# A decoder layer on eight cores: the wide input-projection blocks in four full token tiles with fp32 sample rows, modulation rows turned by transpositions, biases added by VectorE

## The chip, the cores and the metric

The kernel runs on the 8 NeuronCores of one Trainium2 chip, each core with the same program and its own part of the tokens. Nothing is exchanged between cores. The metric is the device time in microseconds of the slowest core.

## The reference, cut to what matters

One layer of a hybrid decoder: 512 prompt tokens and 8 sequences of 4 sample tokens, model width 2048.

```python
mod = jnp.dot(jax.nn.silu(c), w_ada[l]) + b_ada[l]          # 6 x 2048 per condition
sh1, sc1, g1, sh2, sc2, g2 = jnp.split(mod[:, None, :], N_MOD, axis=-1)
h = rmsnorm(x, g_mix[l]) * (1 + sc1) + sh1
z = jnp.dot(h, w_in[l])
zq, zk, zv, zu, gq, gk, gv, gg, ga = jnp.split(z, split_idx, axis=-1)
...   # window attention (q, k, v), pooling (u), gated linear attention (gq, gk, gv, ga), gate gg
x = x + g1 * jnp.dot(mix, w_out[l])
h2 = rmsnorm(x, g_ffn[l]) * (1 + sc2) + sh2
gate, up = jnp.split(jnp.dot(h2, w_gu[l]), 2, axis=-1)
x = x + g2 * jnp.dot(jax.nn.silu(gate) * up, w_down[l])
```

The gated linear attention carries a state over all prompt tokens, so gk, ga and gv are needed for every earlier token and not for a core's own tokens alone.

## The kernel before

A core owns 64 prompt tokens and one sample sequence of 4 tokens (`ROWS_N` = 68 rows). It reads all weights and computes everything for its own rows. For the earlier tokens (`PRIOR` = 448 columns) it computes only the columns gk, ga and gv, 1552 in all. These are the four **wide** blocks of 388 columns.

**Panels.** The weights come as 568 panels, in the order that `stream()` writes (`PANELS`). A panel holds 256 rows of one block's columns: 128 partitions by 1024 fp32 (512 KB), and 388 KB in a wide block. SyncE issues one transfer per panel into a ring of `RAW` = 9 buffers `RW`, and before each it waits until the panel nine places back is used. Two kinds of panel follow:

- A **modulation** panel (`ada_panel`, line 1110) is multiplied in fp32 with the two condition rows. It acts on pairs of panels: four matmuls, each in its own group of 32 array columns, run side by side, and then both panels count as used. A block has 8 panels. At its end ScalarE copies the four partial rows from PSUM to `RWS`. For sc1, sh1, sc2 and sh2 TensorE then multiplies the copy with a selecting matrix (`turn`, line 1206), which sums the four parts and turns the rows into columns, and VectorE adds the bias. For g1 and g2 one matmul brings the bias row and another spreads the sums over 68 rows (`spread`, lines 1214 and 1216).
- A **weight** panel is split in two halves. ScalarE rounds it to `WH` (line 546), VectorE subtracts to get the rest `WL` (line 800, written over the raw panel), both `AHEAD` = 4 panels early. TensorE then runs three passes (lines 1160, 1161, 1162: high by high, low by high, high by low) for every token tile and each of the panel's two slices of 128 rows. Each fp32r pass streams the panel's columns once.

A wide panel has five token tiles: the own 68 rows from `HOH` and `HOL`, three tiles of 128 and one that streams 68 for 64 kept rows, out of `HH` and `HL`. That is 5 x 2 x 3 = 30 matmuls of 388 columns. Whatever the rows of a tile, the columns streamed are the same.

**Order.** The first nine modulation blocks come first, since h needs sc1 and sh1. The eight panels of `wide0` are placed singly between them, two for each of the four groups of features in which h becomes ready (`h_rows`, `h_parts`). `stream()` then mixes kvu, wide1 to wide3, gq and q with the other modulation blocks so that counted array columns and bytes advance together. `SIDE_AT` ties small steps (turns, spreads, the gate and state matmuls of the linear attention, attention itself) to panels. After wide3 comes a chain of such steps (`gaT`, `z0` to `z4`, `ln`, `b`, `br1` to `br4`, `A`, `S0`) between the panels of gq and q, then gg0, gg1, the output projection, and the FFN with 256 panels of 512 KB.

Each engine runs its list in the order of panels. ScalarE's list has, at panel n, first the rounding of panel n + 4, then the copy of a finished modulation block or of a finished weight block out of PSUM:

```python
for n, (b, i) in enumerate(PANELS):
    if n + AHEAD < N_PANELS and n + AHEAD not in BESIDE_H2:
        hi(n + AHEAD)
    if n == LAST[b]:
        rows(b) if is_ada(b) else evacuate(b, n)
```

So where panel n ends a modulation block and panel n + 4 (or n + 3, one step earlier) is a weight panel, the copy to `RWS` stands behind the landing of that panel.

## Time and profile before

| what | value |
|---|---|
| time, median of 2 runs | 1047.18 us (1045.59 to 1048.78) |
| the profiled execution, its own time | 1054.3 us |
| its span on the slowest core (core 4) | 1052.5 us |
| spans of the eight cores | 1036.6 to 1052.5 us |
| TensorE busy | 929.0 us (88%) |
| VectorE, ScalarE busy | 540.9 us, 478.8 us |
| HBM read | 299.21 MB, 286 GB/s over the span |
| chain that ended last | TensorE 61%, DMA 24%, ScalarE 6%, VectorE 5% |

In the page's strip of 40 slices each digit is the busy share of 26.3 us in tenths. The first six slices are the modulation blocks with wide0, the slices up to the 15th the wide blocks with more modulation blocks, slices 16 to 21 the linear attention and the attention, the last 16 the FFN. The shares of the DMA engines and the GB/s beside the TensorE digits tell which of the two is behind.

### The profile page before, as it was taken

To read this page: it belongs to the slowest core of one execution; us is meant where nothing else is said; L and a number is where in the kernel's file an instruction comes from. 1 tells how busy PE (TensorE), PEld (TensorE's weight loads), DVE (VectorE), ACT (ScalarE), POOL (GpSimd) and SP (SyncE) were. 2 spreads that over 40 slices of the span, in tenths; PEclk is the share of its full clock that TensorE was granted. 3 is DMA by queue.
4 is the path that set the end of the run, shared out by engine and by line. 5 is a ranking of instruction groups with operands and counts; after the bars stand their busy time and mean duration, and the time that the engine had idled before them with its cause. 6 is when DMAs were issued, how large, how long until landed. Compare 5 with 4: busy or idle time off the path is not lost.

```text
span 1052.5 us, 11499 instructions; the slowest of 8 cores (1036.6 to 1052.5 us)
## 1 busy us (share of the span) xinstructions
PE 929.0 (88%) x4473; PEld 543.7 (52%) x4473; DVE 540.9 (51%) x585; ACT 478.8 (45%) x581; POOL 44.6 (4%) x47
## 2 busy tenths in 40 slices
PE   1966788999899997999989979989999999989896
PEld 0433456766676763335555635544555455445553
DVE  0252223411111112625347867877888787777875
ACT  1211113411212114624435647767766676666764
POOL 1100000000000003000002400000000000000000
PEclk9968888999999998798878969999999999999998
DMA  9899987998899999877348959999999999999994
GB/s 278 275 310 297 290 258 208 310 291 264 279 296 316 291 277 299 280 278 240 99 142 281 336 184 305 342 325 332 335 329 341 325 343 322 337 331 328 323 328 147
DMA packets 84716, 301.85 MB, mean 287 GB/s; under 512 B 9860, under 2 KB 10145, under 8 KB 84592
## 3 DMA queue, kind: packets, MB, share of 16 engines
q1 hardware_dynamic: 83030, 296.87, 86.7%
q0 software_dynamic: 1344, 4.01, 1.4%
q8 instruction: 36, 0.59, 0.2%
q10 hardware_dynamic: 288, 0.23, 0.1%
q14 instruction: 18, 0.15, 0.1%
HBM read 299.21 MB, written 1.93 MB: 286 GB/s over the span
## 4 chain that ended last, share of the span: by engine, by line
PE 61%; DMA 24%; ACT 6%; DVE 5%; issue 3%; SPq 0%; ACTq 0%; DVEq 0%
DMA RW<-in_weights 24%; PE PB L1160 15%; PE PB L1162 14%; PE PB L1161 14%; PE PB L1110 7%; ACT WH L546 3%; DVE WL L800 3%; PE PB L1206 1%; PE PB L1170 1%; PE PB L1216 1%; PE PB L1344 1%; PE PB L1214 1%; PE PB L1355 1%; ACT RWS L549 1%; PE PB L1224 1%
## 5 line engine op out<-in xcount | busy, mean ns | idle before, releaser
L800 DVE TENSOR_TENSOR WL<-RW,WH 128x1024 fp32r<-128x1024 f32 (+2 forms) x370 | 443.6, 1213 | 304.1 <-ACT WH L546 300.1
L546 ACT ACTIVATE WH<-RW 128x1024 fp32r<-128x1024 f32 (+2 forms) x376 | 384.5, 1031 | 324.1 <-DMA RW<-in_weights 319.5
L1160 PE MATMUL PB<-WH,H2H 128*68 128x512 f32 x352 | 143.1, 407 | 15.1 <-DVE WL L800 11.2
L1162 PE MATMUL PB<-WL,H2H 128*68 128x512 f32 x352 | 139.5, 396 | 0.0
L1161 PE MATMUL PB<-WH,H2L 128*68 128x512 f32 x352 | 139.3, 396 | 0.0
L1110 PE MATMUL PB<-RW,CS 128*32 128x512 f32 x768 | 106.5, 656 | 12.4 <-DMA RW<-in_weights 12.4
L1160 PE MATMUL PB<-WH,HH 128*128 128x388 f32 (+2 forms) x272 | 93.0, 342 | 0.0
L1161 PE MATMUL PB<-WH,HL 128*128 128x388 f32 (+2 forms) x272 | 92.8, 341 | 0.0
L1162 PE MATMUL PB<-WL,HH 128*128 128x388 f32 (+2 forms) x272 | 92.5, 340 | 0.0
L1160 PEld LDWEIGHTS PB<-WH,H2H 128*68 128x68 f32 x352 | 48.9, 139 | 68.3 <-DVE WL L800 37.0
L1160 PE MATMUL PB<-WH,AH 128*68 128x512 f32 x176 | 71.5, 406 | 11.3 <-DVE WL L800 11.0
L1160 PE MATMUL PB<-WH,HOH 128*68 128x388 f32 (+2 forms) x160 | 67.6, 422 | 12.6 <-DVE WL L800 12.5
L1161 PE MATMUL PB<-WH,AL 128*68 128x512 f32 x176 | 70.4, 400 | 0.0
L1162 PE MATMUL PB<-WL,AH 128*68 128x512 f32 x176 | 70.4, 400 | 0.0
L1162 PEld LDWEIGHTS PB<-WL,H2H 128*68 128x68 f32 x352 | 48.9, 139 | 33.1 <-issue 1.0
L1162 PE MATMUL PB<-WL,HOH 128*68 128x388 f32 (+2 forms) x160 | 63.5, 397 | 0.0
L1161 PE MATMUL PB<-WH,HOL 128*68 128x388 f32 (+2 forms) x160 | 63.2, 395 | 0.0
L1161 PEld LDWEIGHTS PB<-WH,H2L 128*68 128x68 f32 x352 | 49.2, 140 | 25.4 <-issue 1.2
L1160 PEld LDWEIGHTS PB<-WH,HOH 128*68 128x68 f32 (+1 forms) x160 | 24.2, 151 | 65.6 <-issue 33.0
L1160 PEld LDWEIGHTS PB<-WH,HH 128*128 128x128 f32 (+1 forms) x272 | 49.4, 182 | 2.9
L1161 PEld LDWEIGHTS PB<-WH,HL 128*128 128x128 f32 (+1 forms) x272 | 49.3, 181 | 2.5
L1162 PEld LDWEIGHTS PB<-WL,HH 128*128 128x128 f32 (+1 forms) x272 | 49.0, 180 | 2.4
(217 smaller groups left out, 740.0 us busy)
## 6 DMA issues: line engine op xcount, KB each, us to landing
RW<-in_weights SPq DMA_DIRECT2D x520, 512.0 KB, 8.7
RW<-in_weights SPq DMA_DIRECT2D x32, 388.0 KB, 7.6
RW<-in_weights SPq DMA_DIRECT2D x16, 384.0 KB, 7.6
XP<-in_x_t SPq DMA_DIRECT2D x4, 896.0 KB, 13.5
XO<-in_x_own_t SPq DMA_DIRECT2D x1, 664.0 KB, 6.0
SS<-in_gla_state POOLq DMA_DIRECT2D x1, 512.0 KB, 12.1
XTK<-in_x_own POOLq DMA_DIRECT2D x1, 512.0 KB, 4.7
out_gla_prompt<-S POOLq DMA_DIRECT2D x1, 512.0 KB, 5.0
```

The source lines that it names most:

```text
L546: a.activation(WH[s % HIS][:, 0:w], RW[n % RAW][:, 0:w], ACT.Copy).then_inc(S["w_hi"], 1)
L549: return a.activation(out, src, func, **kw).then_inc(S[sem], 1)
L800: d.tensor_tensor(WL[n % RAW][:, 0:w], RW[n % RAW][:, 0:w], WH[s % HIS][:, 0:w].bitcast(F32), ALU.subtract)\
L1110: mm = e.matmul(PB[32 * j:32 * j + 32, ADA_BANK, :], CS[:, PK * (i - 1) + j, :], RW[at][:, NB * (j % PK):NB * (j % PK) + NB], start=(i == ...
L1160: e.matmul(out, h[:, k, cols], wh, start=first, stop=False)
L1161: e.matmul(out, l[:, k, cols], wh, start=False, stop=False)
L1162: mm = e.matmul(out, h[:, k, cols], wl, start=False, stop=last)
L1170: e.matmul(acc_bank(("ss", 0))[:, 0:PRIOR], cst("ones"), SQ[k % 4][:, :], start=(k == 0), stop=(k == KT - 1))
L1206: mm = e.matmul(out[:, 2 * f:2 * f + 2], RWS[:, P * f:P * f + P], cst("sel"), start=True, stop=True)
L1214: e.matmul(out, cst("ones")[0:1, 0:ROWS_N], bias, start=True, stop=False)
L1216: done(e.matmul(out, cst("spread"), RWS[:, :], start=False, stop=True))
L1224: mm = e.transpose(out[:, ROWS_N * f:ROWS_N * f + ROWS_N], src[:, P * f:P * f + P], ident[0:ROWS_N, 0:ROWS_N])
```

## The change

- The own 64 prompt rows are put behind the 448 prior ones in `HH` and `HL`, which makes 512 columns and four token tiles of 128. A wide panel has 24 matmuls in three passes. `W` is filled by six copies in place of five.
- The 4 sample rows are computed from the raw fp32 panel: `HS` holds h of the sample rows in 4 of 32 columns, and for each pair of wide panels `sample` issues four fp32 matmuls side by side, as `ada_panel` does. At the end of a wide block ScalarE copies the four parts to `WS`, TensorE sums them with `FD` (`fold`), and ScalarE copies the result to the sample rows of `W[0]`. `gaT0` waits for the last of these.
- The raw panel must live until `sample`, so the low half of a wide panel goes to one of three new buffers `WX`. Both panels of a pair count as used only behind the second's `sample`.
- Wide panels stand in pairs in `stream()`, and its count of array columns for them is smaller.
- `turn` transposes the four 128-column pieces of `RWS` and VectorE sums the four parts and then adds the bias. `spread` is one matmul and VectorE adds the bias, which now comes as 68 rows in two transfers (557 KB for each of g1 and g2) and not as one row.

```diff
-TILES = ((PRIOR, ROWS_N, ROWS_N), (320, P, P), (192, P, P), (64, P, P), (0, ROWS_N, 64))
+TILES = ((PRIOR, ROWS_N, ROWS_N), (320, P, P), (256, P, P), (128, P, P), (0, P, P))
 N_PRIOR = len(TILES) - 1
+HELD = (slice(0, ROWS_N), slice(64, P), slice(0, P), slice(0, P), slice(0, P))
+SAMPLE = 4
...
-        if group >= 0 and at in places:
-            out.append(("wide0", 4 // PK * group + places.index(at)))
+        if group >= 0 and at == places:
+            out += [("wide0", 4 // PK * group), ("wide0", 4 // PK * group + 1)]
...
+    work = [((x,), 0) for x in whole("kvu0", "kvu1")] + [((x, y), 0) for x, y in zip(wide[::2], wide[1::2])]
...
+for _k, _b in enumerate(WIDE):
+    beside(LAST[_b] + (2 if _k < 3 else 0), f"fold{_k}")
...
+    WX = [sb(f"WX{i}", [P, PK * WIDE_W], F32R) for i in range(N_WX)]
+    HS = sb("HS", [P, KT, 32])
+    WS = sb("WS", [P, WIDE_W])
+    FD = sb("FD", [P, DEC_T])
...
+    def low(n):
+        if n in WIDE_PANELS:
+            return WX[WIDE_PANELS.index(n) % N_WX]
+        return WL[n % RAW]
...
-                sp.dma_start(G1[0:1, :], ins["b_g1"][0:1, :]).then_inc(S["b_g1_in"], 16)
+                for r in ROW_PARTS:
+                    sp.dma_start(G1[r, :], ins["b_g1"][r, :]).then_inc(S["b_g1_in"], 16)
...
+                    if t == SAMPLE:
+                        if y:
+                            side_done(a, f"fold{y - 1}")
+                        copy(WS[:, :], src, "acc_act")
+                    elif t == 0:
+                        a.activation(W[0][0:OWN_P, x], src[P - OWN_P:P, :], ACT.Copy)
+                        copy(W[1][HELD[1], x], src[0:P - OWN_P, :], "acc_act")
+                    else:
+                        copy(W[t + 1][:, x], src, "acc_act")
...
+            a.activation(HH[:, k, PRIOR:NH], XO[:, k, 0:OWN_P], ACT.Copy)
...
+            if n in WIDE_PANELS[N_WX:]:
+                panel_done(d, WIDE_PANELS[WIDE_PANELS.index(n) - N_WX])
...
-            d.tensor_tensor(out, side_bank(f"turn{x}")[:, 0:8].rearrange("p (f s) -> p f s", s=2),
-                            CN[:, b0:b0 + 4].unsqueeze(2).broadcast_to([P, 4, 2]), ALU.add).then_inc(S["side_dve"], 1)
+            parts = side_bank(f"turn{x}").rearrange("p (f j q) -> p f q j", f=4, j=4)[:, :, 0:2, :]
+            d.tensor_reduce(out, parts, AX_X, ALU.add).then_inc(S["side_dve"], 1)
+            d.wait_ge(*side_sem(f"turn{x}"))
+            d.tensor_tensor(out, out, CN[:, b0:b0 + 4].unsqueeze(2).broadcast_to([P, 4, 2]), ALU.add)\
+                .then_inc(S["mod_added"], 1)
...
-            d.tensor_scalar(out, side_bank(f"spread{x}")[0:ROWS_N, :], 1.0, None, ALU.mult).then_inc(S["side_dve"], 1)
+            d.wait_ge(S[f"b_{m}_in"], 32)
+            d.tensor_tensor(out, side_bank(f"spread{x}")[0:ROWS_N, :], out, ALU.add).then_inc(S["side_dve"], 1)
...
+            d.tensor_scalar(HS[:, k, 0:DEC_T], XO[:, k, OWN_P:ROWS_N], 1.0, None, ALU.mult).then_inc(S["h_sample"], 1)
...
+                    d.tensor_tensor(HL[:, k, PRIOR:NH], XO[:, k, 0:OWN_P], HH[:, k, PRIOR:NH].bitcast(F32), ALU.subtract)\
+                        .then_inc(S["h_sample"], 1)
+                    d.wait_ge(S["h_sample"], 2 * g + 2)
...
+            if b in WIDE:
+                at = P * (3 - t)
...
+        def sample(n, b, i):
+            for j in range(4):
+                at = n_of(b, i - 1 + j // PK) % RAW
+                mm = e.matmul(acc_bank((b, SAMPLE))[32 * j:32 * j + 32, 0:WIDE_W], HS[:, PK * (i - 1) + j, :],
+                              RW[at][:, WIDE_W * (j % PK):WIDE_W * (j % PK) + WIDE_W], start=(i == 1),
+                              stop=(i == panels_of(b) - 1))
+                if j % PK == PK - 1:
+                    mm.then_inc(S["used"], 1)
...
+                if b in WIDE and t == SAMPLE:
+                    if i % 2:
+                        sample(n, b, i)
+                    return
...
-                mm = e.matmul(out[:, 2 * f:2 * f + 2], RWS[:, P * f:P * f + P], cst("sel"), start=True, stop=True)
+                mm = e.transpose(out[:, P * f:P * f + P], RWS[:, P * f:P * f + P], ident)
...
-            m, g = ADA[x].split(".")
-            bias = (G1 if m == "g1" else G2)[0:1, NB * int(g):NB * int(g) + NB]
             out = bank(f"spread{x}", ROWS_N)
-            e.wait_ge(S[f"b_{m}_in"], 16)
-            e.matmul(out, cst("ones")[0:1, 0:ROWS_N], bias, start=True, stop=False)
             e.wait_ge(S["ada_rows"], x + 1)
-            done(e.matmul(out, cst("spread"), RWS[:, :], start=False, stop=True))
+            done(e.matmul(out, cst("spread"), RWS[:, :], start=True, stop=True))
 
         def turn_rows(step, src, wait=None):
...
+            e.wait_ge(*side_sem("fold3"))
...
+        def fold(x):
+            out = bank(f"fold{x}")
+            e.wait_ge(*acc_sem(WIDE[x], SAMPLE))
+            e.wait_ge(S["fold_made"], 1)
+            done(e.matmul(out[OWN_P:ROWS_N, 0:WIDE_W], FD[:, :], WS[:, :], start=True, stop=True))
```

The diff says little of the order. TensorE around the first wide panels before: the last matmuls of `wide0`'s first panel (HH and HL are h's halves, WH and WL the panel's, RW a raw panel, CS the condition), two modulation pairs, and the first of the next wide panel.

```order
L1160 MATMUL PB<-WH_67,HH 68x388
L1161 MATMUL PB<-WH_67,HL 68x388
L1162 MATMUL PB<-WL_66,HH 68x388
L1110 MATMUL PB<-RW_49,CS 32x512 x2
L1110 MATMUL PB<-RW_50,CS 32x512 x2
L1110 MATMUL PB<-RW_51,CS 32x512 x2
L1110 MATMUL PB<-RW_52,CS 32x512 x2
L1160 MATMUL PB<-WH_68,HOH 68x388
L1161 MATMUL PB<-WH_68,HOL 68x388
```

The same place in the changed kernel: the last matmuls of `wide0`'s second panel (WX is the low half), the fp32 sample matmuls over both raw panels, then three modulation pairs and the transpositions.

```order
L1238 MATMUL PB<-WH_68,HH 128x388
L1239 MATMUL PB<-WH_68,HL 128x388
L1240 MATMUL PB<-WX_105,HH 128x388
L1198 MATMUL PB<-RW_57,HS 32x388 x2
L1198 MATMUL PB<-RW_49,HS 32x388 x2
L1170 MATMUL PB<-RW_50,CS 32x512 x2
L1170 MATMUL PB<-RW_51,CS 32x512 x2
L1170 MATMUL PB<-RW_52,CS 32x512 x2
L1170 MATMUL PB<-RW_53,CS 32x512 x2
L1170 MATMUL PB<-RW_54,CS 32x512 x2
L1170 MATMUL PB<-RW_55,CS 32x512 x2
L1284 MATMUL PB<-CN,RWS 128x128 x4
```

Two wide panels now stand back to back, and the buffers RW_57 and RW_49 are both held until the sample matmuls.

ScalarE at the same place before: the rounding of `wide0`'s first panel, the copy of block sc1.1, the rounding of the second wide panel, the copy of sh1.1.

```order
L546 ACTIVATE WH_67<-RW_57 128x776
L549 ACTIVATE RWS<-PB 128x512
L546 ACTIVATE WH_68<-RW_53 128x776
L549 ACTIVATE RWS<-PB 128x512
L607 ACTIVATE HOH<-XO 128x332
```

ScalarE there in the changed kernel.

```order
L574 ACTIVATE WH_67<-RW_57 128x776
L574 ACTIVATE WH_68<-RW_49 128x776
L577 ACTIVATE RWS<-PB 128x512 x2
L645 ACTIVATE HOH<-XO 128x332
L646 ACTIVATE HH<-XO 128x4x64
```

The copy of sc1.1, for which the transposition waits, now stands behind the rounding of two wide panels and not of one.

TensorE at the end of wide3 in the changed kernel: the last sample matmuls, the fold, the transpositions of ga (`gaT`), and the modulation pairs ahead of gq. Before, the fold was not there and two pairs, not three, stood ahead of gq.

```order
L1198 MATMUL PB<-RW_50,HS 32x388 x2
L1325 MATMUL PB<-WS,FD 4x388
L1317 MATMUL PB<-CN,W_94 16x64
L1317 MATMUL PB<-CN,W_88 16x68
L1317 MATMUL PB<-CN,W_97 16x128
L1317 MATMUL PB<-CN,W_96 16x128
L1317 MATMUL PB<-CN,W_95 16x128
L1305 MATMUL PB<-CN,KVU_85 128x128
L1306 MATMUL PB<-CN,KVU_84 128x68
L1170 MATMUL PB<-RW_51,CS 32x512 x2
L1170 MATMUL PB<-RW_52,CS 32x512 x2
```

Wide3 ends at panel 199 of 568 in place of 209: ten modulation panels that stood ahead of it now stand between the panels of gq and q. Panel 252 (gg0) and all after it are where they were.

## Rows read from the trace of the kernel before

**Rows 1.** Windows by stage, core 4: microseconds, busy and count of each engine, clock, DMA

```profile
0.00:70.00 70.00, 37.06 (x188) 17.29 (x192) 19.80 (x27) 14.27 (x21) 8.66 (x14) 0.88 0.90 287
70.00:175.00 105.00, 82.68 (x472) 54.12 (x468) 26.59 (x57) 17.72 (x24) 0.00 (x0) 0.83 0.88 276
205.00:398.00 193.00, 185.11 (x1131) 132.60 (x1128) 25.85 (x38) 30.17 (x46) 0.00 (x0) 0.99 0.92 289
398.00:480.00 82.00, 71.30 (x281) 26.98 (x282) 34.86 (x38) 40.12 (x59) 9.79 (x18) 0.88 0.89 286
480.00:560.00 80.00, 76.52 (x343) 41.09 (x342) 33.66 (x51) 33.29 (x66) 4.59 (x5) 0.81 0.49 151
620.00:1052.00 432.00, 395.05 (x1640) 218.33 (x1640) 336.71 (x312) 292.41 (x305) 3.80 (x3) 0.97 0.94 312
```

**Rows 2.** Waits of SyncE's queue, 205 to 398 us: total, times, longest

```profile
SPq L463 <- PE PB L1162: 109.5, 24, 6.2
SPq L463 <- PE PB L1110: 36.4, 31, 3.4
```

**Rows 3.** Timeline of TensorE: start, duration, instruction, count, [idle before <-releaser]

```profile
142.73 1.92 PE L1110 MATMUL PB<-RW,CS 128*32 128x512 f32 x16
144.58 0.39 PE L1160 MATMUL PB<-WH,HOH 128*68 128x388 f32 x1
...
298.12 0.34 PE L1162 MATMUL PB<-WL,HH 128*128 128x388 f32 x1
298.30 0.34 PE L1160 MATMUL PB<-WH,HH 128*128 128x388 f32 x1
```

**Rows 4.** Timeline: a spread, a turn, and the step behind wide3

```profile
232.92 1.07 PE L1214 MATMUL PB<-G,CN 1*68 1x512 f32 x2
233.92 1.07 PE L1216 MATMUL PB<-RWS,CN 128*68 128x512 f32 x2
...
269.74 1.02 PE L1206 MATMUL PB<-CN,RWS 128*128 128x2 f32 x8 [2.40 <-ACT RWS L549]
270.69 1.06 PE L1110 MATMUL PB<-RW,CS 128*32 128x512 f32 x8
...
397.81 2.00 ACT L549 ACTIVATE W<-PB 68x388 f32<-68x388 f32 x5 [7.63 <-PE PB L1162]
399.96 0.80 PE L1241 MATMUL PB<-CN,W 128*16 128x128 f32 x5 [2.19 <-ACT W L549]
```

**Rows 5.** Timeline of one cycle of the first stage, wide0's third panel at its end

```profile
71.70 0.59 PE L1160 MATMUL PB<-WH,HOH 128*68 128x388 f32 x1
...
93.58 1.06 PE L1110 MATMUL PB<-RW,CS 128*32 128x512 f32 x8 [2.37 <-DMA RW<-in_weights]
98.40 0.85 ACT L546 ACTIVATE WH<-RW 128x776 fp32r<-128x776 f32 x1 [5.61 <-DMA RW<-in_weights]
99.15 0.58 ACT L549 ACTIVATE RWS<-PB 128x512 f32<-128x512 f32 x1
99.88 1.84 PE L1206 MATMUL PB<-CN,RWS 128*128 128x2 f32 x8 [5.23 <-ACT RWS L549]
101.65 1.93 PE L1110 MATMUL PB<-RW,CS 128*32 128x512 f32 x8
103.51 0.59 PE L1160 MATMUL PB<-WH,HOH 128*68 128x388 f32 x1
```

**Rows 6.** Transfers of line 463 from issue to landing, 70 to 175, then 205 to 398

```profile
DMA to landing us min/median/max: 3.3/8.5/13.5
DMA to landing us min/median/max: 3.5/7.1/10.7
```

**Rows 7.** Chain of waits, 397 to 480 us: start, duration, what; then late transfers' landing

```profile
401.15 1.92 PE PB L1110 x16
403.50 15.57 DMA RW<-in_weights
...
SS<-in_gla_state POOLq DMA_DIRECT2D x1, 512.0 KB, 12.1
```

**Rows 8.** Timeline of TensorE, the last matmul of kvu1 and the first of wide1

```profile
204.23 0.33 PE L1162 MATMUL PB<-WL,HOH 128*83 128x384 f32 x1
204.43 0.40 PE L1160 MATMUL PB<-WH,HOH 128*68 128x388 f32 x1
```

More of the change, by code:

```diff
@@ L33 @@
 NX = SEQ + DEC_T
+NH = PRIOR + OWN_P
 WIN, HD, KVH, GRP = 128, 64, 2, 4
@@ L239 @@
 RAW, HIS, AHEAD = 9, 6, 4
+N_WX = 3
+WIDE_PANELS = [n for n, (b, _) in enumerate(PANELS) if b in WIDE]
 BESIDE_H2 = [AT["gate0", k] for k in range(AHEAD - COVER, AHEAD)]
@@ L437, in side_sem, with added @@
         return S[e], v
+    def added(x):
+        return S["mod_added"], sum(not b.startswith("g") for b in ADA[:x + 1])
     def side_of_ada(x):
@@ L623, in by_head, with folded @@
             return x[:, 0:4 * n].rearrange("p (h t) -> p h t", t=n)
+        def folded(x):
+            step = f"fold{x}"
+            read(step, (W[0][OWN_P:ROWS_N, WIDE_W * x:WIDE_W * x + WIDE_W], side_bank(step)[OWN_P:ROWS_N, 0:WIDE_W]))
         def gate_in(x):
-            step, c = f"gaT{x}", (slice(320, NX), slice(0, 320))[x]
+            step, c = f"gaT{x}", (slice(384, NX), slice(0, 384))[x]
             a.wait_ge(S["ga_ones"], 1)
@@ L731, in act_hi @@
             copy(AH[:, k, :], by_head(bank(step)), "act_hi")
-        side = {
+        side = {f"fold{x}": lambda x=x: folded(x) for x in range(len(WIDE))}
+        side |= {
             "gaT0": lambda: gate_in(0), "gaT1": lambda: gate_in(1),
@@ L839, in h_rows @@
             d.wait_ge(S["mod_done"], g + 1)
-            d.wait_ge(*side_sem(f"turn{2 * g + 1}"))
+            d.wait_ge(*added(2 * g + 1))
             d.wait_ge(S["xn"], 2 * g + 2)
@@ L1371, in gla_out @@
             done(mm)
-        side = {
+        side = {f"fold{x}": lambda x=x: fold(x) for x in range(len(WIDE))}
+        side |= {
             "gaT0": lambda: gate_in(0), "gaT1": lambda: gate_in(1), "kT": keys_turned, "qT": lambda: turn_rows("qT", Q, acc_sem("q")), "pd": pool_diff, "py": pool_out,
```

135 lines of the change are left out of this document (77 added, 58 removed).

## The prediction

> **What bounds the kernel now.** I read the windows by stage first. They are to show which of TensorE and the transfers is behind. In the FFN the DMA share is 0.94 over 432 us, at 312 GB/s, with the clock at 0.97 [rows 1]; it is bound by transfers, and the change leaves it as it is, so what happens earlier moves its start and nothing else. From 480 to 560 us the share is 0.49 and TensorE is busy for 76.5 of 80 us [rows 1]: the attention's small steps bind, the ring is full, and this too is unchanged. The change acts on three stretches before that. From 205 to 398 us TensorE is busy for 185 of 193 us at a clock of 0.99, while the transfers have a share of 0.92 [rows 1]. The waits of SyncE's queue then show why the transfers are not at 1.00: for 109.5 us, 24 times, the queue waits for a wide panel's last matmul to free a buffer [rows 2]. TensorE binds here, and the transfers have only 8% left. From 0 to 175 us neither is full (TensorE 82.7 of 105 us from 70 on, share 0.88, clock 0.83 [rows 1]); there the timeline shows a cycle. From 398 to 480 us the chain of waits shows the linear attention's steps with one transfer of 15.57 us in it [rows 7].
>
> The profiled execution took 1054.3 us for a span of 1052.5 us. It is 7.1 us above the median of 1047.18 us. I sum against its own time and carry the difference over to the median. A change under 2%, 21 us, is about what can't be told from none.
>
> **TensorE's work.**
> - Removed: 6 matmuls in each of 32 wide panels. They follow each other by 298.30 - 298.12 = 0.18 us [rows 3]: 192 x 0.18 = 34.6 us.
> - Added, sample matmuls: two modulation pairs of 512 columns take 144.58 - 142.73 = 1.85 us [rows 3], so one of 388 columns takes 0.925 x 388/512 = 0.70 us. For 16 pairs 11.2 us.
> - Added, folds: one fp32 matmul of 512 columns takes 233.92 - 232.92 = 1.00 us [rows 4], a fold so 0.76 us; four are 3.0 us.
> - Spreads: the bias matmul goes, 8 x 1.00 = 8.0 us [rows 4].
> - Turns: eight records in 270.69 - 269.74 = 0.95 us before; five transpositions took 0.80 us [rows 4], so four take 0.64 us. 16 x 0.3 = 5 us saved. VectorE gets one small operation more in each, hidden behind the modulation panels that follow, except where `wide0` waits for h.
>
> In sum 34.6 + 8.0 + 5 - 11.2 - 3.0 = 33 us less work. How much of it comes out at the end is another question.
>
> **First stage, to 205 us: 4 us longer.** The cycle runs from 71.70 to 103.51 us, 31.8 us: a wide panel, modulation pairs, the second wide panel, pairs that wait for transfers (2.37 us), then the landing of the next wide panel at 98.40 us, its rounding 0.85 us, the copy to RWS 0.58 us, the turn 1.84 us, a pair 1.93 us [rows 5]. Now two wide panels must land and be rounded before that copy: one more transfer of 397 KB, 1.3 us at 312 GB/s [rows 1], and 0.75 us of rounding, +2.0 us. The turn gets 0.6 us shorter at this clock. The buffers: the ring's tenth panel was issued after one wide panel, 30 x 0.18 = 5.4 us at full clock, and is now issued after the pair, 48 x 0.18 + 0.70 = 9.3 us; its landing comes up to 3.9 us later, but the panels behind it are no longer held by the second wide one. Between 0 and 3.9 us I take 0.6, since a whole run of transfers still fits behind it. So +2 us in each of two cycles and +1.4 us in the first. The last pair saves 12 x 0.18 - 0.70 = 1.5 us; spread 8 saves 1.0; fold 0 costs 0.76 us and a wait, as five copies out of PSUM took 2.00 us [rows 4], six take 2.4, and one pair of 0.93 us hides a part: +2.2. The sum is +5.1, and I take 4, as the saved work of the three earlier pairs hides some. Bounds: -5 (all of this stage's saved work counts) to +13 (the full 3.9 us in each cycle).
>
> **Wide1 to wide3: 13 us shorter.** 24 panels: -24 x 6 x 0.18 = -25.9; 12 sample groups +8.4; two folds with their waits +4.4; three spreads -3.0; seven turns -2.1. Sum -18.2 us. Against it stands the ring. A transfer alone took 3.5 us from issue to landing at least, 7.1 in the median [rows 6]. When a pair ends, seven panels are loaded at best and two buffers come free. Five of the eleven runs of modulation panels between pairs are eight long, so the next wide panel is issued only then and needs 3.5 us, 0.85 for rounding and about 1.0 for the low half, against 3.7 us of modulation work; at three places a turn or spread also stands behind such a landing. That is 0 to 3 us at each of five places, 0 to 15 in all; I take 5. The three buffers WX cost nothing: with runs of six or more panels between pairs, the panel three places back in that list has long been used when VectorE comes to it. Ten modulation panels leave this stretch and enter the next, 5.5 us with a turn in each, zero in sum.
>
> **398 to 480 us: 3 us longer.** Fold 3 and its copies stand ahead of gaT: before, TensorE waited 2.19 us for five copies [rows 4]; now six copies, the fold, one more copy: +1.5 us. Three spreads save 3.0. The ten moved panels are 5.2 MB, 18 us of transfer at the 286 GB/s of this stretch, which has a share of 0.89 and so 9 us free; late loads by POOL are queued there too (12.1 us for one of 512 KB) [rows 1, 7]. Bounds 0 and 18 us; I take 4.5, as TensorE has its own work to do meanwhile. Sum +3.
>
> The bias rows are 1.1 MB, 3.5 us of transfers at 312 GB/s, half of it in the first stage; I count 0.5 us. Nothing else is on the path.
>
> Sum: +4 - 13 + 3 + 0.5 = -5.5 us, 1049 us for the profiled execution and **1042 us** for the median.
>
> **The rivals.**
> - *TensorE's saving comes through.* No cost from the ring, none from moved transfers: first stage -3, then -18.2, then -1.5 (fold 3 less spreads): 23 us, 1024 us. For it: TensorE's 185 of 193 us, and that even after it the 289 x 0.193 = 55.8 MB of the stretch would take 179 us at 312 GB/s [rows 1]. Against it: the 109.5 us of the queue's waits, which pairs make longer.
> - *Slower: the held pair lets TensorE wait, and the clock falls.* Place: the run behind each wide pair. Before, an idle time of 5.23 us was followed by a turn of 1.84 us, one of 2.40 us by the same turn in 1.02 us [rows 4, 5]: the first at 1.2 GHz, the second at 2.4. The price of one fall is 0.8 + 0.9 us and some 1.2 us in the first wide matmuls, 2.9 us. With the full 13 us in the first stage, -18.2 + 15 + 5 x 2.9 = +11 in the second, +4 in the third, it is 28 us slower, 1075 us; with half of the falls and of the first stage's cost 1062. It decides when waits behind a pair come near 5 us rather than 2.4. The Trainium skill ("TensorE: Matmul & The Clock Gate", section "HAM oscillation — how this bites in real kernels") says that waits for transfers between bursts of matmuls drop the clock again and again. By that rule the forecast of waits of 1 to 3 us is safe or not as they add up with the copy to RWS; the trace agrees at 5.23 us.
> - *The moved transfers bind.* From 398 to 480 us the 18 us of added transfers count with only their free 9 us taken off, and the first stage gives +7: 8 us slower, 1055 us.
>
> **How the numbers follow.** Forecast 0.48 (1032 to 1053), first rival 0.25, second 0.13, third 0.14. The range is 1024 to 1064: it leaves out the lower part of the first rival and the upper part of the second. Faster by over 2% (below 1026): 0.17 of the first rival and 0.02 of the forecast. Slower by over 2% (above 1068): 0.07 of the second and 0.01 of the third.
>
> **What would show it.** Matmuls that still follow each other by 0.18 us, and sample groups of 0.70 us: else the work is mis-sized. The start of wide1's first matmul about 4 us later than before [rows 8]. The end of wide3 at about 384 us, ten panels earlier in the list. SyncE's waits for the sample matmuls, fewer but longer, up to 10 us. Waits of TensorE for VectorE's low half or for RWS behind runs of eight; with none of them the first rival holds. A clock under 0.95 in the windows of wide1 to wide3 speaks for the second. A DMA share of 0.97 and more behind wide3, with TensorE idle, speaks for the third. From gg0 on each duration should be as before. If the FFN takes longer or shorter, the whole argument fails.

## The result, and the profile after

The changed kernel took **1081.68 us** in the median of 11 runs (1075.72 to 1109.94), the kernel before 1048.07 us in 10 runs beside them (1045.12 to 1057.76). The ratio is **1.0301**, with a 95% interval of 1.0265 to 1.0337: 3% slower, where 1042 us and no change were forecast. In some executions the cores of one die ran at a lower clock and took some per cent longer; they count in the medians of this document and not in its ratios and intervals. The profiled execution took 1077.21 us, 22.9 us more than the one of before.

The page of the changed kernel: the span, TensorE's row of part 1, the strips of the granted clock, the DMA share and the GB/s, and the chain that ended last.

```profile
span 1075.4 us, 11311 instructions; the slowest of 8 cores (1057.2 to 1075.4 us)
...
PE 902.3 (84%) x4337; PEld 523.9 (49%) x4337; DVE 546.6 (51%) x610; ACT 484.8 (45%) x593; POOL 45.8 (4%) x48
...
PEclk9966777999899997888996998999999999999999
DMA  9888778876677877989634996999999999999994
GB/s 279 278 288 262 215 231 257 273 295 208 241 251 268 292 237 250 325 296 310 228 111 163 315 350 226 334 325 341 321 337 336 332 334 332 327 343 316 331 330 180
...
PE 57%; DMA 27%; ACT 5%; DVE 5%; issue 4%; SPq 1%; ACTq 0%; DVEq 0%
```

TensorE is busy 902.3 us in place of 929.0, so the work did get less. In the slices from the third to the 15th the DMA share is 6 to 8, with 208 to 295 GB/s. The chain gives 27% to transfers, before 24%.

The windows by stage on core 2, the slowest (columns as in [rows 1]). The ends are those of `wide0`, of kvu1 (the start of wide1), of wide3, of q and of gg1.

```profile
70.00:186.00 116.00, 79.25 (x428) 47.63 (x428) 27.30 (x67) 16.45 (x24) 0.00 (x0) 0.73 0.78 244
219.00:420.00 201.00, 165.71 (x1008) 121.42 (x1006) 27.13 (x44) 30.64 (x48) 0.00 (x0) 0.94 0.74 256
420.00:515.00 95.00, 77.33 (x319) 28.48 (x319) 35.92 (x41) 43.57 (x62) 9.78 (x18) 0.84 0.92 302
515.00:588.00 73.00, 69.54 (x336) 39.03 (x338) 31.94 (x48) 29.34 (x61) 4.60 (x5) 0.87 0.48 154
642.00:1075.00 433.00, 393.76 (x1658) 219.71 (x1658) 341.37 (x319) 294.20 (x309) 4.34 (x4) 0.98 0.94 315
```

Against [rows 1] the main row is the second. The stretch of wide1 to wide3 had TensorE busy for 185 of 193 us and a share of 0.92. Now TensorE is busy for 166 of 201 us and the share is 0.74. **Neither is full any more.** The clock fell from 0.99 to 0.94 here and from 0.83 to 0.73 in the first stage. In the FFN the share, the rate and TensorE's busy time are as they were.

What TensorE waited for in that stretch after (total, times, longest), and then what the kernel before waited for from 205 to 398 us:

```profile
PE PB L1290 <- ACT RWS L577: 11.6, 3, 7.0
PE PB L1238 <- DVE WX L845: 9.4, 4, 3.1
PE PB L1284 <- ACT RWS L577: 5.8, 4, 3.3
PE PB L1170 <- DMA RW<-in_weights: 4.4, 2, 2.7
PE PB L1325 <- issue: 4.0, 2, 2.0
```

```profile
PE PB L1206 <- ACT RWS L549: 4.9, 4, 2.4
PE PB L1160 <- DVE WL L800: 2.0, 1, 2.0
PE PB L1214 <- issue: 0.8, 1, 0.8
```

7.7 us of waits became 35.2 us. That is 27.5 us more idle time against 19.4 us less busy time, and the stretch is 8 us longer although ten modulation panels left it. The waits for ScalarE's copy to RWS and for VectorE's low half are in the main waits for transfers too: both engines stand behind a wide panel that has not landed.

The queue of SyncE in the same stretch, after:

```profile
SPq L490 <- PE PB L1198: 115.6, 12, 13.5
SPq L490 <- PE PB L1170: 39.6, 25, 9.5
```

Before, the total was the same and its pieces were short: 109.5 us in 24 waits, the longest 6.2 us [rows 2]. Now there are 12 waits, for the sample matmuls, up to 13.5 us.

**The first stage, waits.** What TensorE waited for from 70 us to the start of wide1, after and then before:

```profile
PE PB L1170 <- DMA RW<-in_weights: 20.8, 11, 3.0
PE PB L1284 <- ACT RWS L577: 15.1, 5, 7.0
```

```profile
PE PB L1206 <- ACT RWS L549: 12.5, 5, 5.2
PE PB L1110 <- DMA RW<-in_weights: 6.0, 4, 2.4
```

Most of what came on top are direct waits for modulation panels, 20.8 us in place of 6.0.

**One cycle of the first stage.** The timeline from the end of `wide0`'s first pair, answering to [rows 5] (start, duration, instruction, count, idle before and its releaser):

```profile
82.19 2.76 PE L1170 MATMUL PB<-RW,CS 128*32 128x512 f32 x24
...
85.78 0.63 PE L1284 MATMUL PB<-CN,RWS 128*128 128x128 f32 x4 [0.83 <-ACT RWS L577]
87.18 1.06 PE L1170 MATMUL PB<-RW,CS 128*32 128x512 f32 x8 [0.77 <-DMA RW<-in_weights]
...
90.57 1.39 PE L1170 MATMUL PB<-RW,CS 128*32 128x512 f32 x8 [2.32 <-DMA RW<-in_weights]
94.26 1.93 PE L1170 MATMUL PB<-RW,CS 128*32 128x512 f32 x8 [2.30 <-DMA RW<-in_weights]
97.95 1.94 PE L1170 MATMUL PB<-RW,CS 128*32 128x512 f32 x8 [1.76 <-DMA RW<-in_weights]
102.66 0.85 ACT L574 ACTIVATE WH<-RW 128x776 fp32r<-128x776 f32 x1 [11.73 <-DMA RW<-in_weights]
104.05 0.85 ACT L574 ACTIVATE WH<-RW 128x776 fp32r<-128x776 f32 x1 [0.55 <-DMA RW<-in_weights]
104.81 0.58 ACT L577 ACTIVATE RWS<-PB 128x512 f32<-128x512 f32 x1
105.53 1.09 PE L1284 MATMUL PB<-CN,RWS 128*128 128x128 f32 x4 [5.65 <-ACT RWS L577]
106.55 1.94 PE L1170 MATMUL PB<-RW,CS 128*32 128x512 f32 x8
108.41 0.69 PE L1238 MATMUL PB<-WH,HH 128*128 128x388 f32 x1
108.90 0.53 PE L1239 MATMUL PB<-WH,HL 128*128 128x388 f32 x1
109.23 0.52 PE L1240 MATMUL PB<-WX,HH 128*128 128x388 f32 x1
```

Four of TensorE's modulation steps now wait for their panels, 0.8 to 2.3 us each, where one did before. Then come two landings and two roundings ahead of the copy to RWS, and 5.65 us of idle time. After it the transpositions take 1.09 us, where they took 0.63 us at 85.78, and the first ten or so matmuls of the pair follow each other by 0.33 us and not by 0.18: the clock is at 1.2 GHz.

Why the modulation panels come late is seen in the strip of GB/s. First the changed kernel from 108 to 132 us, each number 0.6 us; the pair with its sample matmuls runs from 108.41 to 119.39 us. Then the kernel before from 103 to 127 us, around the single panel that starts at 103.51 us.

```profile
GB/s 355 382 376 307 348 212 266 335 389 266 137 27 0 0 0 0 0 0 0 0 0 0 61 102 171 389 341 355 341 341 321 164 150 246 239 287 348 300 280 314
```

```profile
GB/s 292 255 307 301 374 396 430 430 348 178 55 27 61 253 307 321 294 287 225 307 369 253 287 212 232 355 198 307 355 362 300 382 253 198 294 307 273 374 332 304
```

For ten slices, **6 us, nothing is transferred**, since the ring is full and both wide panels' buffers are held. Before, the rate only fell to 27 to 61 GB/s for 1.8 us. When the pair ends at 119.39 us, two buffers are given back and the next transfer needs 5.4 us from issue to landing, as the trace gives for the one issued at 119.6 us. (The last 1.6 us of the gap are behind that issue, before its first bytes move.) Modulation panels in the meantime are used faster than they land, and each pair of them is waited for.

**Behind wide3.** The timeline at its end, answering to the last two of [rows 4], and the transfer that stands in the chain there:

```profile
422.20 0.52 ACT L577 ACTIVATE WS<-PB 128x388 f32<-128x388 f32 x1
422.82 1.45 PE L1325 MATMUL PB<-WS,FD 128*4 128x388 f32 x2 [2.85 <-issue]
...
424.31 0.48 ACT L655 ACTIVATE W<-PB 4x388 f32<-4x388 f32 x1 [1.59 <-PE PB L1325]
424.94 1.11 PE L1317 MATMUL PB<-CN,W 64*16 64x64 f32 x5 [0.67 <-ACT W L655]
```

```profile
430.97 14.71 DMA RW<-in_weights
```

From the last sample matmul (419.11 + 0.86 us) to gaT it is 5.0 us, before 2.2 us [rows 4].

**All eight cores.** The slowest core of one trace need not be like the slowest of another. So here are the means over the cores of each profiled execution, in us, cut at the last matmul of kvu1 and the last weight matmul of wide3. The experiments are described below.

| | before | the change | e5 | e13 | e9 | e12 |
|---|---|---|---|---|---|---|
| to the end of kvu1 | 202.0 | 213.1 | 211.8 | 209.5 | 201.7 | 199.4 |
| wide1 to wide3 | 194.3 | 199.6 | 187.6 | 188.5 | 182.8 | 182.2 |
| behind wide3 | 646.5 | 654.4 | 659.9 | 658.1 | 650.0 | 654.1 |
| sum | 1042.8 | 1067.0 | 1059.3 | 1056.1 | 1034.6 | 1035.7 |

The change lost 11 us in the first stage, 5 in the wide stretch and 8 behind it, where 5.5 us of work had moved in.

### The profile page after: what moved, and what is told of

It reads as the page before. It is cut to its first block, busy times and chain, and to the rows that moved or that the text cites. A ratio compares the mean times of both kernels' runs of the same rounds, so it can differ in the third digit from the quotient of the medians.

```text
span 1075.4 us, 11311 instructions; the slowest of 8 cores (1057.2 to 1075.4 us)
## 1 busy us (share of the span) xinstructions
PE 902.3 (84%) x4337; PEld 523.9 (49%) x4337; DVE 546.6 (51%) x610; ACT 484.8 (45%) x593; POOL 45.8 (4%) x48
## 4 chain that ended last, share of the span: by engine, by line
PE 57%; DMA 27%; ACT 5%; DVE 5%; issue 4%; SPq 1%; ACTq 0%; DVEq 0%
DMA RW<-in_weights 27%; PE PB L1238 14%; PE PB L1239 13%; PE PB L1240 13%; PE PB L1170 5%; ACT WH L574 3%; DVE WL L845 2%; PE PB L1248 1%; PE PB L1198 1%; PE PB L1290 1%; PE PB L1428 1%; PE PB L1284 1%; ACT RWS L577 1%; PE PB L1439 1%; DVE X L1042 1%
## 5 line engine op out<-in xcount | busy, mean ns | idle before, releaser
L845 DVE TENSOR_TENSOR WL<-RW,WH 128x1024 fp32r<-128x1024 f32 (+1 forms) x338 | 411.2, 1230 | 169.7 <-ACT WH L574 166.1
L845 DVE TENSOR_TENSOR WX<-RW,WH 128x776 fp32r<-128x776 f32 x32 | 30.8, 967 | 178.8 <-ACT WH L574 178.7
L1238 PE MATMUL PB<-WH,HH 128*128 128x388 f32 (+1 forms) x272 | 98.3, 361 | 10.3 <-DVE WX L845 10.3
L1239 PE MATMUL PB<-WH,HL 128*128 128x388 f32 (+1 forms) x272 | 96.4, 354 | 0.0
L1240 PE MATMUL PB<-WX,HH 128*128 128x388 f32 x256 | 90.6, 354 | 0.0
L1240 PE MATMUL PB<-WL,AH 128*68 128x512 f32 x176 | 70.3, 399 | 0.0
L1238 PEld LDWEIGHTS PB<-WH,HH 128*128 128x128 f32 x272 | 55.0, 202 | 29.6 <-DVE WX L845 16.9
L1170 PEld LDWEIGHTS PB<-RW,CS 128*32 128x32 f32 x768 | 21.7, 116 | 92.8 <-issue 85.8
L1239 PEld LDWEIGHTS PB<-WH,HL 128*128 128x128 f32 x272 | 54.7, 201 | 0.0
L1240 PEld LDWEIGHTS PB<-WX,HH 128*128 128x128 f32 x256 | 51.1, 199 | 0.0
L1238 PE MATMUL PB<-WH,HOH 128*68 128x512 f32 (+1 forms) x96 | 42.1, 438 | 3.1 <-DVE WL L845 2.9
```

The source lines that it names most:

```text
L845: d.tensor_tensor(low(n)[:, 0:w], RW[n % RAW][:, 0:w], WH[s % HIS][:, 0:w].bitcast(F32), ALU.subtract)\
L1170: mm = e.matmul(PB[32 * j:32 * j + 32, ADA_BANK, :], CS[:, PK * (i - 1) + j, :], RW[at][:, NB * (j % PK):NB * (j % PK) + NB], start=(i == ...
L1238: e.matmul(out, h[:, k, cols], wh, start=first, stop=False)
L1239: e.matmul(out, l[:, k, cols], wh, start=False, stop=False)
L1240: mm = e.matmul(out, h[:, k, cols], wl, start=False, stop=last)
```

## The experiments

My theory after the result: the pairs let the transfers run dry, because TensorE takes 10 us over two panels in which too few buffers come free, and afterwards TensorE waits for what was not loaded, in part with a fallen clock. The rivals: the modulation part costs something; the sample matmuls, folds and copies cost more than their count; the ten moved panels bind. The twelve runs came in three sets, each on one chip with the kernel before beside them, so ratios within a set are the ones to compare; the 1.0301 of the change was measured apart from all three. Each ratio below is that of an experiment to the kernel before, with its 95% interval.

### First set: which part, and which property of it

**e1_modulation_only.** The kernel before with the modulation part of the diff alone.

```diff
-                mm = e.matmul(out[:, 2 * f:2 * f + 2], RWS[:, P * f:P * f + P], cst("sel"), start=True, stop=True)
+                mm = e.transpose(out[:, P * f:P * f + P], RWS[:, P * f:P * f + P], ident)
...
+            d.tensor_tensor(out, side_bank(f"spread{x}")[0:ROWS_N, :], out, ALU.add).then_inc(S["side_dve"], 1)
```

> The kernel before with the modulation part of the change alone (transpositions in the turns, biases added by VectorE, bias rows as 68 rows); the wide blocks as before. Theory A (the wide pairs: buffers of a pair are held to its end, transfers come late, TensorE waits and its clock falls): ratio to before 0.990 to 1.000, since only 8 matmuls of 1.00 us and some 0.3 us per turn go and 3.5 us of transfers come. Rival B (the modulation part costs: bias transfers in the transfer-bound first stage, longer turns): 1.010 to 1.025.

Measured: 1049.91 us against 1060.46 us, ratio 0.9893 (0.9825 to 0.9961). This part gains about 11 us (4 to 19 by the interval); 8.0 us for spreads and 5 us for turns had been summed.

**e2_wide_only.** The changed kernel with the modulation part put back as it was (the diff above with its signs turned).

> The changed kernel with the modulation part taken back (selecting matmuls and bias matmuls as before, one bias row); the wide blocks as changed. Theory A: 1.025 to 1.040 against before, nearly all of the loss or a little more. Rival B: 1.005 to 1.015.

Measured: 1108.65 us, ratio 1.0383 (1.0275 to 1.0491). The loss is in the wide part. 0.989 x 1.038 is 1.027, so within the intervals the two parts explain the whole.

**e3_pairs_held.** The kernel before with its five tiles and no sample matmuls, with wide panels in pairs whose buffers are both released at the second's end.

```diff
-    work = [(x, 0) for x in whole("kvu0", "kvu1", *WIDE[1:])]
+    work = [((x,), 0) for x in whole("kvu0", "kvu1")] + [((x, y), 0) for x, y in zip(wide[::2], wide[1::2])]
...
+                    if b in WIDE and i % 2 and t == 4 and j == PK - 1:
+                        before_last.then_inc(S["used"], 1)
```

> The kernel before, five token tiles and its own arithmetic, but with the wide panels in pairs in the list and both panels of a pair counted as used only at the end of the second. Theory A: the pair alone does the harm, 1.025 to 1.045 against before (no matmul is saved, so a little more than the change). Rival C (the fp32 sample matmuls, the folds and their waits cost it): 1.000 to 1.008.

Measured: 1107.7 us, ratio 1.0435 (1.0364 to 1.0505). With none of the new arithmetic, and none of its saving, the loss is all there. Its window from the start of wide1 to the end of wide3, and TensorE's two largest waits in it:

```profile
224.00:449.00 225.00, 191.95 (x1106) 138.61 (x1104) 25.33 (x37) 28.26 (x44) 0.10 (x1) 0.92 0.70 240
```

```profile
PE PB L1211 <- ACT RWS L551: 11.7, 3, 5.8
PE PB L1162 <- DVE WL L802: 11.6, 5, 5.0
```

The same picture as in the change: share 0.70, clock 0.92, waits behind wide panels that had not landed.

**e5_sample_first.** The changed kernel with the sample matmuls ahead of the second panel's passes. The first buffer of a pair comes free 4.2 us earlier.

```diff
+            if b in WIDE and i % 2:
+                sample(n, b, i)
             for t in range(ALL_TILES.get(b, 1)):
...
-                    if i % 2:
-                        sample(n, b, i)
+                    if i % 2:
+                        mm.then_inc(S["used"], 1)
                     return
```

> The changed kernel with the sample matmuls of a pair issued ahead of the second panel's matmuls, so that the first panel's buffer is free 4.2 us earlier; no other change. Theory A: first stage shorter by 2 to 4 us in each of four cycles and the waits behind runs of eight by 1 to 3 us, so 10 to 20 us off, 1.010 to 1.020 against before. Rivals B and C: no difference, 1.028 to 1.032.

Measured: 1077.22 us, ratio 1.0143 (1.0069 to 1.0217). The same work in the same panel order, with one buffer back earlier, loses half as much. Its stretch of wide1 to wide3:

```profile
213.00:404.00 191.00, 165.71 (x1009) 119.25 (x1007) 26.84 (x45) 30.69 (x49) 0.00 (x0) 0.96 0.84 272
```

TensorE's busy time is that of the change to the hundredth (by chance: over the cores it is 163 to 168 us), and the stretch is 10 us shorter: what changed is the share, 0.84. The other half of the expectation missed. The first stage was to become 8 to 16 us shorter, and in the mean of the cores it is 1.3 us shorter (211.8 against 213.1 us). What the earlier buffer gives back, it gives back in the wide stretch, 12 us.

### Second set: order or hold, and a kernel without either

**e4_pairs_free.** As e3, but each panel is released at its own last matmul.

```diff
-                    if b in WIDE and i % 2 and t == 4 and j == PK - 1:
-                        before_last.then_inc(S["used"], 1)
-            if b not in WIDE or i % 2:
-                mm.then_inc(S["used"], 1)
+            mm.then_inc(S["used"], 1)
```

> The kernel before with the wide panels in pairs, as in the third experiment, but each panel is released at its own last matmul. Theory A (the hold does the harm: two buffers come back together, 10 us after the first of them was needed): without the hold most of the 4.4% is gone, ratio to before 0.995 to 1.015. Rival B (the order does it: two roundings ahead of the copy to RWS, and two wide panels that have to land together): 1.025 to 1.045.

Measured: only one of its four runs can be compared, so no interval is given: 1079.27 us, against 1058.1 us in the mean of the seven such runs of the kernel before, which is 2.0% more. That lies between what the theories expected, and rests on one run. The window, on core 7:

```profile
211.00:419.00 208.00, 186.56 (x1109) 137.21 (x1108) 26.20 (x38) 28.84 (x44) 0.00 (x0) 0.95 0.78 260
```

The share is 0.78 even without the hold. By this the hold is not the whole cause: two wide panels one behind the other do harm by themselves, and the hold adds to it (225 against 208 us for the stretch).

**e9_singles.** The changed kernel with wide panels placed singly, and each panel's own sample matmuls, in two of the four column groups, ahead of its passes. The raw buffer is free at once; a count of its own guards WX and WH.

```diff
-        def sample(n, b, i):
-            for j in range(4):
-                at = n_of(b, i - 1 + j // PK) % RAW
+        def sample(n, b, i):
+            for j in range(PK):
+                q = PK * (i % 2) + j
...
+            mm.then_inc(S["used"], 1)
...
+                    mm.then_inc(S["wide_mm"], 1)
```

> The changed kernel with wide panels placed singly, as before, and the sample matmuls of each panel (two of the four column groups) ahead of its three passes, which frees the raw buffer at once; the low half and the rounded half are guarded by a count of their own. TensorE has 16 groups of 0.70 us more than in the change, 22 us less than before. Theory A (the time a buffer is held sets the loss): a buffer comes free about 4.5 us earlier than in the kernel before, so TensorE's saving comes through: ratio to before 0.965 to 0.985. Rival B (the sample matmuls, the sixth copy and the folds cost more than their count): 1.00 to 1.02.

Measured: 1053.67 us against 1064.95 us, ratio 0.9897 (0.9811 to 0.9982). The theory's sign is right and its size was too large (0.965 to 0.985 expected). The rival's 1.00 to 1.02 is out. Its window on core 1, to the last matmul of wide3, and the two largest waits of TensorE there:

```profile
204.00:391.00 187.00, 175.53 (x1017) 123.12 (x1015) 27.13 (x44) 31.51 (x49) 0.00 (x0) 0.95 0.90 281
```

```profile
PE PB L1201 <- ACT KVU L580: 3.4, 1, 3.4
PE PB L1331 <- issue: 3.2, 2, 1.8
```

With 12 more sample groups and two more modulation panels in it than in the change the stretch is 14 us shorter (187 against 201 us; 17 us in the mean of the cores), the share is 0.90, and no wait for RWS or a low half is over 2.3 us. The clock is at 0.95 on this core and at 0.97 to 0.99 on cores 2 to 5, where all cores of the change have 0.90 to 0.94. So with the waits gone the clock came back too, and this run alone does not tell the two apart.

**e10_old_count.** The changed kernel with the planner's former count for a wide panel.

```diff
-        return 13 * PK * WIDE_W
+        return 15 * PK * WIDE_W
```

> The changed kernel with the count of array columns for a wide panel that the kernel before uses (15 in place of 13), so that no modulation panels move behind wide3. Theory A (the loss is made at the pairs): as the change, ratio to before 1.02 to 1.035. Rival C (the ten moved panels bind behind wide3): 1.01 or less.

Measured: 1082.63 us, ratio 1.0216 (1.0104 to 1.0328). It is slower than before, as the theory of the pairs expects, and its interval overlaps that of the change. By the two ratios the ten moved panels cost something like 1% or nothing.

**e11_mod_rows_first.** The kernel before with the modulation part, and with the copy to RWS ahead of the rounding.

```diff
+            if n == LAST[b] and is_ada(b):
+                rows(b)
             if n + AHEAD < N_PANELS and n + AHEAD not in BESIDE_H2:
                 hi(n + AHEAD)
-            if n == LAST[b]:
-                rows(b) if is_ada(b) else evacuate(b, n)
+            if n == LAST[b] and not is_ada(b):
+                evacuate(b, n)
```

> The kernel before with the modulation part of the change, and with ScalarE's copy of a finished modulation block ahead of the rounding of panel n + 4 and not behind it. If the landing ahead of that copy costs what the cycle of the first stage shows (an idle time of 5 us of TensorE, twice, and smaller ones later), it is 5 to 12 us faster than the modulation part alone (0.989): ratio to before 0.975 to 0.985. Rival: TensorE waits for the same landing one step later, at the wide panel itself, and the ratio stays at 0.985 to 0.995.

Measured: 1040.11 us, ratio 0.9807 (0.9691 to 0.9923). The interval reaches into both expectations, so it does not decide between them.

### Third set: the order alone, the ring alone

**e13_pairs_raw_free.** The kernel of the singles with the order of the change. One thing differs from e9: where the wide panels stand.

```diff
-        if group >= 0 and at in places:
-            out.append(("wide0", 4 // PK * group + places.index(at)))
+        if group >= 0 and at == places:
+            out += [("wide0", 4 // PK * group), ("wide0", 4 // PK * group + 1)]
...
-    work = [((x,), 0) for x in whole("kvu0", "kvu1")] + [((x,), 0) for x in wide]
+    work = [((x,), 0) for x in whole("kvu0", "kvu1")] + [((x, y), 0) for x, y in zip(wide[::2], wide[1::2])]
...
-N_FIRST, WIDE_AFTER = 9, ((9, 13), (5, 7))
+N_FIRST, WIDE_AFTER = 9, (9, 5)
```

> The kernel of the singles with one thing put back: the wide panels stand in pairs, in the order of the change. Each panel's raw buffer is still free right at the panel's start. Theory A (what counts is how long buffers are held): near the singles, ratio to before 0.985 to 1.00. Theory B (what counts is that TensorE works 10 us on two panels, in which two buffers come free while the transfers could bring six, so that they run dry and TensorE waits for them afterwards, however early the two are free): 1.01 to 1.03.

Measured: 1089.44 us against 1055.27 us, ratio 1.0171 (1.0112 to 1.0230) from the two of its four runs that can be compared, 1068.88 and 1072.65 us. With the hold gone altogether, the order by itself turns 1% faster into 1.7% slower (the singles of this same set, e12 below, ran at 0.9913). The strip of GB/s around the second pair of `wide0` on core 3, from 108 to 132 us:

```profile
GB/s 335 430 232 307 307 171 362 410 403 335 416 321 294 205 232 273 184 20 0 0 0 0 0 41 150 382 355 307 273 96 266 369 341 321 307 266 246 321 328 362
```

Five slices, 3 us, without a byte, between the 6 us of the change and none before. And the stretch of wide1 to wide3, to its last matmul:

```profile
215.00:403.00 188.00, 171.65 (x1009) 118.86 (x1007) 27.33 (x45) 31.18 (x48) 0.00 (x0) 0.98 0.84 276
```

The clock is at 0.98, the share at 0.84. TensorE is idle for 16 of 188 us, before for 8 of 193. By the table of all cores the order does most of its harm elsewhere: against e12 it costs 10 us in the first stage and 6 us in the wide stretch. In the first stage TensorE waits 18.5 us for modulation panels (e12: 8.7) and 19.3 us for the copy to RWS (e12: 10.9), on the slowest core of each. Two things come with the order, then: transfers that run dry, and a copy that stands behind two landings in place of one. Which share of the loss each has is not shown, since no run has pairs with the copy ahead of the roundings.

**e15_ring_of_8.** The kernel before with one raw buffer less.

```diff
-RAW, HIS, AHEAD = 9, 6, 4
+RAW, HIS, AHEAD = 8, 6, 4
```

> The kernel before with a ring of eight raw buffers in place of nine, and nothing else. If the nine buffers are only just enough for one wide panel between modulation pairs (theories A and B), a buffer less lets transfers and TensorE wait in turn as the change does: ratio 1.01 to 1.04, and a DMA share under 0.88 in the stretch of wide1 to wide3. If the ring has room to spare (rival: the loss is in what the pairs make ScalarE and VectorE do): 1.00 to 1.005.

Measured: 1077.27 us, ratio 1.0215 (1.0144 to 1.0286). The ring of nine has no room to spare even for single panels; taking one buffer costs 2.15%, some 70% of the change's 3.0%. The share in the stretch, on core 4, fell less than the 0.88 I had expected:

```profile
210.00:408.00 198.00, 186.86 (x1131) 133.36 (x1129) 25.85 (x38) 29.95 (x45) 0.00 (x0) 0.98 0.89 281
```

**e12_singles_rows_first** and **e14_singles_old_count.** e9 with the edit of e11, and that one with the count of 15 (edit of e10).

> The kernel of the singles with ScalarE's copy of a finished modulation block ahead of the rounding of panel n + 4. If the gain of this move over the modulation part alone (0.981 against 0.989) is real and adds up: ratio to before 0.975 to 0.985. If it was the spread of the runs: 0.985 to 0.995, as the singles.

> The same as the third kernel of this set, with the count of 15 for a wide panel, so that wide3 ends at the panel where it ended before and no modulation panels stand behind it that were ahead of it. Behind wide3 the singles took 96 us to the end of q on the slowest core, against 80 us before. If that is the price of the moved panels, and not their own work done later, the ratio to before falls by 0.003 to 0.01 against the third kernel; if it is work that moved, both are equal within 0.003.

Measured: 0.9913 (0.9884 to 0.9942) and 0.9881 (0.9835 to 0.9927). The copy to RWS ahead of the rounding adds nothing that shows with single panels. The step from 13 to 15 gives 0.003, at the edge of what was expected and inside the intervals, so it does not decide.

**Kernels that beat both.** The modulation part alone 0.9893, with the copies first 0.9807 (0.9691 to 0.9923), the singles 0.9897, with the copies first and the count of 15 (e14) 0.9881 (0.9835 to 0.9927). Each beats the kernel before by about 1 to 2%, and, by the quotient of the ratios, the change by 4 to 5%. Which is the fastest is not settled, since they ran in different sets and their intervals overlap.

## Why the prediction was wrong, point by point

- **What bounds the kernel: right.** TensorE from wide1 to wide3, the transfers in the FFN. From 642 us on the share is 0.94 at 315 GB/s, with TensorE busy 394 us, as before from 620 us on (0.94, 312 GB/s, 395 us [rows 1]). That transfers had "only 8% left" in the wide stretch was read, and its meaning was not: a ring with so little room turns any lumpiness into idle time on both sides.
- **TensorE's work: right piece by piece at the full clock, 6 us too good in sum.** Matmuls follow each other by 0.18 us, and a sample group takes 0.68 us (0.70 forecast):

```profile
300.16 0.86 PE L1198 MATMUL PB<-RW,HS 128*32 128x388 f32 x8
300.84 2.76 PE L1170 MATMUL PB<-RW,CS 128*32 128x512 f32 x24
```

  Spreads and turns gave 11 us (13 forecast). The last fold's two records took 1.45 us against 0.76 us, at the lower clock. But TensorE is busy 929.0 - 902.3 = 26.7 us less and not 33. Its idle time rose by 22.9 + 26.7 = 49.6 us, where the forecast of 5.5 us less with 33 us less work came to 27.5 us more. So of the 28 us by which the sum is off for these two cores, 22 are idle time and 6 are busy time; that the 6 are the fallen clock is an estimate, as the pieces have their forecast size where the clock is full.
- **First stage: +4 forecast, with 13 as the upper bound; found +14.8** (wide1 starts at 219.18 us, before at 204.43 [rows 8]; +11 in the mean of the cores). The step that failed is the ring term, for which I took 0.6 of 3.9 us in each cycle, "since a whole run of transfers still fits behind it". It did not fit: 6 us without a byte. The 3.9 us were no bound either. They took the pair at the full clock, 9.3 us, while it lasted from 108.41 to 119.39 us, 11.0 us; and they left out the 5.4 us from the first issue to its landing.
- **Wide1 to wide3: the largest miss.** Wide3 was to end at about 384 us; it ended at 420 us, of which 11 us are the first stage's. So the stretch itself, forecast 18.5 us shorter (13 and 5.5 us of moved panels), came out 8 us longer. The term that failed is the ring again: 5 us taken of 0 to 15, where TensorE's waits went from 7.7 to 35.2 us. The range was made from the runs of eight modulation panels, which I counted as five of eleven; they are four, and seven are of six. Runs of six suffer too: TensorE idles 3.8 us at 248 us and 3.3 us at 374 us, each in a run of six. The landings also hold up the copies to RWS, the largest wait with 11.6 us; "at three places" they were expected.
- **398 to 480 us: +3 forecast, found +7.5** (95 us against 82, less 5.5 us of work that moved in; +5.7 in the mean of the cores). Fold 3 cost 5.0 - 2.2 = 2.8 us and not 1.5. The ten moved panels are in this stretch: 28.70 MB are read in it, the share is 0.92. What they cost in the end is small by e10 and by e14 against e12.
- **Behind q some came back on the slowest core, less in the mean.** q was forecast to end at about 474 us and ended at 515 us, 41 us off; the end of the span was 28 us off (1075.4 against 1047). The 13 us between are in good part chance of which core was slowest. gg0 and gg1 took 78 us on core 4 before, at a clock of 0.82, and 73 us on core 2 after, at 0.87; over all cores they took 70.3 us before and 71.2 us after. The FFN, from its first matmul on, took 430.0 us before and 426.2 us after in the mean, where no difference was forecast. In the eleven experiments that leave the ring at nine buffers it takes 425.7 to 434.2 us, though none of them changes it, so 4 us here are no sign of anything.
- **WX "cost nothing": right,** as of the 178.8 us that VectorE sat idle ahead of these subtractions in the page of the changed kernel, 178.7 us are put down to ScalarE's rounding and none to a wait for a free WX. Bias rows (0.5 us) were not seen apart, and e1, which has them, is faster.
- **The rivals.** The second is what happened, with a chance of 0.13: +13, +11 and +4 us against the found +14.8, +13.5 (8 and the 5.5 us that moved out) and +7.5, and 1075 us against 1081.68. That its sum comes so near is in part luck. In the wide stretch it had 15 us from the ring and 14.5 us from falls of the clock; TensorE's waits grew by 27.5 us there, and its busy time fell by 19.4 us where the counts give 26.6, so the clock has about 7 us, by estimate. A fall of the clock was priced at 2.9 us. The timeline's cycle gives 0.46 us in the transpositions (1.09 less 0.63), 0.9 in the modulation pair and 1.4 us in the pair's first ten matmuls (10 x 0.14), 2.8 us. The point from which it decides, waits near 5 us, was passed at 105.53 (5.65 us) and in the longest wait for RWS (7.0 us). Here the rule of the Trainium skill ("TensorE: Matmul & The Clock Gate", section "HAM oscillation — how this bites in real kernels") holds: waits for transfers between bursts left TensorE at 1.2 GHz, and the clock of the first stage at 0.73. It is a part of the loss and not its root: in e13 the clock of the wide stretch is 0.98, as before, and TensorE still idles twice as long there as before. Over the whole span of the profiled cores the clock has, by estimate, some 6 us of the 28 (more ahead of q, part of it given back behind) and the waiting the rest; no run separates the two. The first rival is out. The third (moved transfers) is at most a small part, with a share of 0.92 where 0.97 was named as its sign.
- **Range and chances.** Most of the loss came from one quantity, how long the transfers stand still behind a pair, and I had entered it twice with a value in the lower part of its range: 0.6 of 3.9 us in a cycle and 5 of 15 us in the wide stretch. Both ranges were too narrow as well. The longest piece of work between two releases is the figure to hold against the ring, and not a median over a smooth stream.

## What to carry to other kernels

Count what a ring of buffers has to bridge: the time from one release to the next at the clock that TensorE will really have there, plus the time from issue to landing, against the buffers times one transfer. Here nine buffers of about 1.6 us each (512 KB at the 315 GB/s of the FFN), 15 us, bridged single wide panels of 5.4 us and not pairs of 9.3 to 11 us, with 4 to 5.4 us to the first landing; and with 10% less busy time TensorE was no earlier through the wide stretch. Passing this count is not enough, though: eight buffers, 13 us, pass it with single panels (5.4 + 5.4 us), and e15 was 2.15% slower. When two heavy pieces need each other's buffers, first try to give them back singly and early (sample matmuls first, one panel at a time): sample matmuls first took 3.0% slower to 1.4%, and one panel at a time made it 1% faster with more matmuls. And when an edit changes order, hold and arithmetic together, test each alone; here the order alone took 2.6% to 2.8% away (1.0171 over the 0.9913 of e12 and the 0.9897 of e9), with no instruction more. And compare all cores before explaining where two slowest cores differ.

## What the runs showed of the hardware that I had not expected

- A transfer of 388 or 512 KB issued into the idle queue behind a pair, with the other cores reading too, took 5.4 us to land in the first stage (issued at 119.6 us) and 4.0 to 4.8 us behind four pairs of the wide stretch (issued at 228.8, 242.9, 261.6 and 284.9 us). The shortest of each kernel in the stretches read here, 3.3 us before [rows 6] and 3.4 us after (issued at 275.0 us), were issued while others were under way. Transfers do not catch up quickly either: behind the gap the rate took 2 us to rise, was 321 to 389 GB/s for some 4 us, and then 150 to 348.
- One raw buffer of nine is worth 2% of the whole kernel (1.0215 in e15), although TensorE was busy for 185 of 193 us in the stretch that needs them most.
- Transposing four 128-column pieces took TensorE 0.63 us at the full clock, and VectorE's sum of them 0.19 us more, against 1.02 us of TensorE for the eight records of the matmuls with a selecting matrix [rows 4].
